# First weight slabs in pieces, the softplus on GpSimd, and the last key squares ahead of the root

### Which function is being tuned?

```python
def even_mixer(xn, h0, conv_buf, attend, w_in, gq, gk, sb_bias, w_conv, b_conv, w_r, b_r, w_i, b_i, lam, w_out):
    proj = xn @ w_in                       # xn = rmsnorm(x) * g_mix
    q, k, v, xb, gb = jnp.split(proj, [W_A, 2 * W_A, 3 * W_A, 3 * W_A + W_B], axis=-1)
    q = rmsnorm(q.reshape(b, t, H_A, HD_A), gq)
    k = rmsnorm(k.reshape(b, t, H_A, HD_A), gk)
    o_a = attend(q, k, v, sb_bias)         # stick-breaking attention, 8 heads of 64
    xc, new_buf = causal_dwconv(xb, conv_buf, w_conv, b_conv)
    h, h_last = rglru(xc, h0, w_r, b_r, w_i, b_i, lam)
    o_b = h * jax.nn.gelu(gb)
    return jnp.concatenate([o_a, o_b], axis=-1) @ w_out, ...

def rglru(xc, h0, w_r, b_r, w_i, b_i, lam):
    r = jax.nn.sigmoid(xf @ w_r + b_r)     # per head block of 64
    i = jax.nn.sigmoid(xf @ w_i + b_i)
    log_a = -C_LRU * r * jax.nn.softplus(-lam)
    a = jnp.exp(log_a)
    u = jnp.sqrt(-jnp.expm1(2.0 * log_a)) * (i * xf)
    u = u.at[:, 0].add(a[:, 0] * h0)
    _, h = lax.associative_scan(_lin_combine, (a, u), axis=1)

# layer 0: even_mixer, then conv_ffn; layer 1: chunked token mixing, then conv_ffn (D 1024, FF 3072)
```

### What does the change do?

1. Of slabs 0 and 1, the first 256 columns (contraction tiles 0 and 1) are loaded by transfers of their own, behind the first window tile; the remaining 768 columns follow behind the second window tile. VectorE makes the high and low parts of both pieces first. It makes the high part of the rest of slab 0 behind the second window tile, and ScalarE that of slab 1.
2. TensorE's passes over each of the contraction tiles 0 to 6 now run high-high and low-high for both output tiles, and then the two passes with the window's low part. The sums of squares are split: two cuts ahead of the second tile's last contraction tile, the third cut behind it.
3. The adding of squares on VectorE runs one tile later, with the two steps that negate lambda ahead of the last of them. Of the softplus, VectorE keeps the reciprocal; the polynomial behind it runs on GpSimd.
4. ScalarE rounds the last key tile's squares ahead of the third square root of the recurrence; before, this came behind that root and a head scale.

```diff
@@ -72,6 +72,7 @@
 SLABS = SLAB_DOWN1 + 3 * KT
 SPLIT = SLAB_Q
 FIRST_SLABS = 2
+PIECE = 2 * P
 
 PAR = {}
 for _name, _n in (("g_mix", 16), ("g_ffn", 16), ("b_conv", 4), ("w_conv", 16), ("b_r", 4), ("b_i", 4), ("lam", 4),
@@ -144,13 +145,27 @@
         self.whole_loaded = [sem(f"whole_slab_loaded{r}") for r in range(WHOLE)]
         self.hi_ready, self.lo_dve, self.lo_pool, self.part_used = (
             sem(n) for n in ("slab_hi_ready", "slab_lo_ready_dve", "slab_lo_ready_pool", "slab_of_tile_used"))
+        self.piece_in = [sem(f"first_piece{n}_in") for n in range(FIRST_SLABS)]
+        self.piece_hi, self.piece_lo = sem("first_piece_hi"), sem("first_piece_lo")
         self.last_use = slab_uses()
         self.next = dict(act=1, dve=0, pool=FIRST_SLABS)
 
     def load(self, sp, n):
         if n >= RING:
             self.wait_raw_free(sp, n - RING)
-        sp.dma_start(self.raw[:, n % RING, :], self.slabs[n]).then_inc(self.loaded[n % RING], 16)
+        first = PIECE if n < FIRST_SLABS else 0
+        sp.dma_start(self.raw[:, n % RING, first:D], self.slabs[n][:, first:D]).then_inc(self.loaded[n % RING], 16)
+
+    def load_piece(self, sp, n):
+        sp.dma_start(self.raw[:, n, 0:PIECE], self.slabs[n][:, 0:PIECE]).then_inc(self.piece_in[n], 16)
+
+    def split_piece(self, dve, n):
+
+        dve.wait_ge(self.piece_in[n], 16)
+        dve.tensor_copy(self.hi[:, n, 0:PIECE], self.raw[:, n, 0:PIECE]).then_inc(self.piece_hi, 1)
+        dve.wait_ge(self.piece_hi, n + 1)
+        dve.tensor_tensor(self.lo[:, n, 0:PIECE], self.raw[:, n, 0:PIECE], self.hi[:, n, 0:PIECE].bitcast(F32),
+                          ALU.subtract).then_inc(self.piece_lo, 1)
 
     def wait_lo(self, eng, n):
 
@@ -180,7 +195,7 @@
 
     def split_first_hi(self, dve):
         dve.wait_ge(self.loaded[0], 16)
-        dve.tensor_copy(self.hi[:, 0, :], self.raw[:, 0, :]).then_inc(self.hi_ready, 1)
+        dve.tensor_copy(self.hi[:, 0, PIECE:D], self.raw[:, 0, PIECE:D]).then_inc(self.hi_ready, 1)
 
     def split_hi(self, act, upto):
         for n in range(self.next["act"], min(upto + 1, SPLIT)):
@@ -191,14 +206,15 @@
                 act.wait_ge(self.hi_ready, 1)
             if n >= RING:
                 self.wait_used(act, n - RING)
-            act.activation(self.hi[:, r, :], self.raw[:, r, :], ACT.Copy).then_inc(self.hi_ready, 1)
+            first = PIECE if n < FIRST_SLABS else 0
+            act.activation(self.hi[:, r, first:D], self.raw[:, r, first:D], ACT.Copy).then_inc(self.hi_ready, 1)
             self.next["act"] = n + 1
 
     def _split_lo(self, eng, who, upto, cols, done):
         for n in range(self.next[who], min(upto + 1, SPLIT)):
             r = n % RING
             eng.wait_ge(self.hi_ready, n + 1)
-            part = slice(0, D) if n < FIRST_SLABS else cols
+            part = slice(PIECE, D) if n < FIRST_SLABS else cols
             eng.tensor_tensor(self.lo[:, r, part], self.raw[:, r, part], self.hi[:, r, part].bitcast(F32), ALU.subtract
                               ).then_inc(done, 1)
             self.next[who] = n + 1
...
@@ -471,6 +487,9 @@
             for k in range(KT):
                 sp.dma_start(x_raw[:, k, :], dram["x"][:, k, :]).then_inc(x_in[k], 16)
                 if k == 0:
+                    w.load_piece(sp, 0)
+                    w.load_piece(sp, 1)
+                elif k == 1:
                     w.load(sp, 0)
                     w.load(sp, 1)
             sp.dma_start(par[:, GAINS:], dram["par"][:, GAINS:]).then_inc(par_in, 16)
@@ -541,26 +560,34 @@
 
                 for k in range(KT):
                     pe.wait_ge(xw_hi, k + 1)
-                    for j in range(2):
-                        if j and k == KT - 1:
-                            window_sums()
-                        for s, (wt_, part) in enumerate(passes(j, k)):
-                            if k == 0 and s == 0:
-                                pe.wait_ge(w.hi_ready, j + 1)
-                            elif k == 0 and s == 1:
-                                w.ready(pe, j)
-                            elif j == 0 and s == 2:
-                                pe.wait_ge(xw_lo, k + 1)
-                            for c, (a, b) in enumerate(CUT):
-                                mm = pe.matmul(banks.out(("x", j, c))[:, 0:b - a], wt_, xw[:, k, part, a:b],
-                                               start=k == 0 and s == 0, stop=k == KT - 1 and s == 2)
-                                if k == KT - 1 and s == 2:
-                                    banks.fill(mm, ("x", j, c))
-
-            def window_sums():
+                    last = k == KT - 1
+                    order = [(j, s) for j in range(2) for s in range(3)] if last else [(0, 0), (0, 1), (1, 0), (1, 1), (0, 2),
+                                                                                       (1, 2)]
+                    for j, s in order:
+                        wt_, part = passes(j, k)[s]
+                        if k == 0 and s == 0:
+                            pe.wait_ge(w.piece_hi, j + 1)
+                        elif k == 0 and s == 1:
+                            pe.wait_ge(w.piece_lo, j + 1)
+                        elif k == 2 and s == 0:
+                            pe.wait_ge(w.hi_ready, j + 1)
+                        elif k == 2 and s == 1:
+                            w.ready(pe, j)
+                        elif j == 0 and s == 2:
+                            pe.wait_ge(xw_lo, k + 1)
+                        if last and (j, s) == (1, 0):
+                            window_sums(0, 2)
+                        for c, (a, b) in enumerate(CUT):
+                            mm = pe.matmul(banks.out(("x", j, c))[:, 0:b - a], wt_, xw[:, k, part, a:b],
+                                           start=k == 0 and s == 0, stop=last and s == 2)
+                            if last and s == 2:
+                                banks.fill(mm, ("x", j, c))
+                window_sums(2, 3)
+
+            def window_sums(first, end):
                 pe.wait_ge(const_in, 16 * 4)
                 pe.wait_ge(sq_added, KT - 1)
-                for c, (a, b) in enumerate(CUT):
+                for c, (a, b) in list(enumerate(CUT))[first:end]:
                     banks.wait_free(pe, ("sum", c))
                     banks.fill(pe.matmul(banks.out(("sum", c))[:, 0:b - a], ones[:, :], sums[:, a:b], start=True,
                                          stop=True), ("sum", c))
@@ -953,14 +980,14 @@
             for k in range(KT):
                 act.wait_ge(x_in[k], 16)
                 act.activation(xw[:, k, 0, :], x_raw[:, k, :], ACT.Copy, scale=column("g_mix", k)).then_inc(xw_hi, 1)
-                if k == 0:
-                    w.split_hi(act, 1)
                 if k >= 3:
                     act.wait_ge(sq_added, k - 2)
                 act.activation(sums[:, :] if k == 0 else squares[:, k % 2, :], x_raw[:, k, :], ACT.Square
                                ).then_inc(sq_ready, 1)
                 act.activation(xn_own[:, k, :], x_raw[:, k, OWN:WIN], ACT.Copy, scale=column("g_mix", k)
                                ).then_inc(own_ready, 1)
+                if k == 1:
+                    w.split_hi(act, 1)
             w.split_hi(act, 3)
             act.wait_ge(minus_lam, 2)
             act.activation(sp_steps[:, 2, :], sp_steps[:, 1, :], ACT.Exp, scale=-1.0).then_inc(exp_lam, 1)
@@ -993,9 +1020,9 @@
             k_squares(3)
             lru_sigmoids(2)
             lru_decay(2)
+            k_squares_hi(3)
             lru_root(2)
             head_scales("ks", 2)
-            k_squares_hi(3)
             q_squares()
 
             head_scales("ks", 3)
@@ -1156,12 +1183,40 @@
                                         in_offset=bass.IndirectOffsetOnAxis(ap=page_rows[:, 0:1], axis=0)
                                         ).then_inc(pages_gathered, 16)
 
+            o = Steps(pool, pool_steps)
+            y, ay, ex, s, s2, p = (sp_steps[:, k, :] for k in range(6))
+
+            def softplus():
+
+                pool.wait_ge(reciprocal_ready, 1)
+                o.did(pool.tensor_tensor(s, ex, s2, ALU.mult))
+                o.after()
+                o.did(pool.tensor_tensor(s2, s, s, ALU.mult))
+                o.after()
+                o.did(pool.tensor_scalar(p, s2, 1.0 / 17, 1.0 / 15, ALU.mult, ALU.add))
+                for c in (13, 11, 9, 7, 5, 3, 1):
+                    o.after()
+                    o.did(pool.tensor_tensor(p, p, s2, ALU.mult))
+                    o.after()
+                    o.did(pool.tensor_scalar(p, p, 1.0 / c, None, ALU.add))
+                o.after()
+                o.did(pool.tensor_tensor(p, p, s, ALU.mult))
+                o.did(pool.tensor_tensor(y, y, ay, ALU.add))
+                o.after()
+                o.did(pool.tensor_scalar(y, y, 0.25, None, ALU.mult))
+                o.after()
+                o.did(pool.tensor_tensor(p, p, y, ALU.add))
+                o.after()
```

(66 more changed lines are left out.)

### What does the profiler show before the change?

How to read it: one execution, slowest core, us unless ns; L and a number is a source line. 1 busy time by engine, 2 the same in 40 slices (tenths; PEclk the granted TensorE clock), 3 DMA queues, 4 the chain that set the end, 5 groups by cost and what they waited for, 6 DMA issues and landing times.

```text
span 568.8 us, 10597 instructions; the slowest of 8 cores (565.8 to 568.8 us)
## 1 busy us (share of the span) xinstructions
PE 546.7 (96%) x4349; PEld 516.1 (91%) x4349; DVE 237.9 (42%) x543; ACT 224.2 (39%) x386; POOL 80.4 (14%) x152
## 2 busy tenths in 40 slices
PE   2999999999999988999999999999999999999998
PEld 2988998988686747999999999999999999999998
DVE  2989573865446475133333320011722333333000
ACT  4953628689698465242212210132424222221000
POOL 0040222232121000111111110000011111111000
PEclk9999999999899999999999999999999999999999
DMA  8933012140566499998998888887779998888850
GB/s 218 323 122 112 2 37 75 38 158 29 222 244 235 141 274 326 290 333 274 265 292 271 285 279 281 288 281 260 233 224 268 300 318 303 284 279 277 281 172 16
DMA packets 37968, 126.72 MB, mean 223 GB/s; under 512 B 4640, under 2 KB 7968, under 8 KB 37408
## 3 DMA queue, kind: packets, MB, share of 16 engines
q1 hardware_dynamic: 37632, 121.85, 65.9%
q0 software_dynamic: 288, 4.19, 1.9%
HBM read 119.00 MB, written 7.02 MB: 222 GB/s over the span
## 4 chain that ended last, share of the span: by engine, by line
PE 80%; ACT 6%; DVE 4%; issue 3%; SPq 3%; DMA 2%; POOL 1%; ACTq 0%; DVEq 0%; POOLq 0%
PE psum L761 58%; PE psum L575 7%; PE psum L614 7%; DMA slab_raw<-slabs 2%; PE psum L659 1%; SPq L472 1%; PE psum L725 1%; PE psum L708 1%; ACT lru_i L890 1%; SPq L481 1%; ACT weights_by_key L1043 1%; PE psum L738 1%; PE psum L696 1%; DVE xc_then_h L1299 1%; PE psum L629 1%
## 5 line engine op out<-in xcount | busy, mean ns | idle before, releaser
L761 PE MATMUL psum<-xn_a,slab_whole 128*128 128x138 f32 (+1 forms) x1536 | 181.8, 281 | 0.0
L761 PEld LDWEIGHTS psum<-xn_a,slab_whole 128*128 128x128 f32 x1536 | 181.4, 190 | 0.0
L761 PE MATMUL psum<-hidden,slab_whole 128*128 128x138 f32 x768 | 90.6, 281 | 0.0
L761 PEld LDWEIGHTS psum<-hidden,slab_whole 128*128 128x128 f32 x768 | 90.4, 190 | 0.0
L575 PE MATMUL psum<-xn_window_split,slab_hi 128*128 128x344 f32 (+1 forms) x288 | 69.6, 321 | 0.7 <-DVE xb_padded L1279 0.7
L1091 ACT ACTIVATE gate_conv<-gate_padded,params 128x142 f32<-128x142 f32 x48 | 24.3, 505 | 95.6 <-DVE gate_padded L1538 95.6
L1525 DVE TENSOR_TENSOR x_residual<-x_residual,psum 128x138 f32<-128x138 f32 (+1 forms) x32 | 9.6, 299 | 106.4 <-PE psum L761 106.4
L1535 DVE TENSOR_TENSOR gate_padded<-psum,rms_scale_own 128x132 f32<-128x132 f32 (+1 forms) x48 | 14.2, 295 | 92.3 <-PE psum L761 87.1
L575 PEld LDWEIGHTS psum<-xn_window_split,slab_hi 128*128 128x128 f32 x288 | 50.3, 189 | 2.0 <-issue 1.1
L575 PE MATMUL psum<-xn_window_split,slab_lo 128*128 128x344 f32 (+1 forms) x144 | 46.3, 322 | 0.0
L614 PE MATMUL psum<-slab_hi,xn_window_split 128*128 128x512 f32 x128 | 42.8, 409 | 0.0
(11 more groups left out here) (201 smaller groups left out, 683.3 us busy)
## 6 DMA issues: line engine op xcount, KB each, us to landing
slab_whole<-slabs SPq DMA_DIRECT2D x176, 512.0 KB, 4.9
slab_raw<-slabs SPq DMA_DIRECT2D x20, 512.0 KB, 5.0
x_window<-x SPq DMA_DIRECT2D x8, 517.0 KB, 12.0
k_pages_of_sequence<-slab_raw SPq DMA_DIRECT2D x1, 2048.0 KB, 7.0
v_pages_of_sequence<-slab_raw SPq DMA_DIRECT2D x1, 2048.0 KB, 7.6
k_pages<-k_pages_of_sequence SPq DMA_DIRECT2D x1, 2048.0 KB, 9.7
v_pages<-v_pages_of_sequence SPq DMA_DIRECT2D x1, 2048.0 KB, 13.6
out_cv<-v_tokens_odd SPq DMA_DIRECT2D x2, 512.0 KB, 7.1
```

The lines of the kernel that those rows point to most:

```text
L761: mm = pe.matmul(out[:, first:T], w.whole_block(n + r, k), src[:, r * KT + k, first:T], start=start and r == 0 and i == 0, stop=stop and last)
```

### How long did it take before?

| | |
|---|---|
| time, median of 3 runs | 571.13 us (570.37 to 571.21) |
| time of the profiled execution | 570.7 us |
| its span on the slowest core (6) | 568.8 us (all cores 565.8 to 568.8) |
| busy: TensorE matmul / VectorE / ScalarE / GpSimd | 546.7 / 237.9 / 224.2 / 80.4 us |
| chain that ended last | TensorE 80%, ScalarE 6%, VectorE 4%, issue 3%, SyncE's queue 3% |
| first matmul starts | 10.20 us |

### Did it help?

Change in run time: -0.66%.

The changed kernel took 567.36 us, median of 8 runs, beside 571.17 us for the kernel before: a ratio of 0.9934 with a 95% interval of 0.9911 to 0.9957, or 3.8 us (2.5 to 5.1). The forecast was 566.4 us, range 564.0 to 569.3. The profiled execution took 565.6 us, its slowest core 563.8 us, and the eight cores 562.0 to 563.8 us.

What follows compares the result with a forecast made beforehand. TensorE, busy 96% of the span, was taken as the bound; removed waits summed as 1.6 + 1.0 + 0.7 + 2.5 - 0.5 = 5.3 us, taken as 4.7, giving 566.4 us, range 564.0 to 569.3.

Steps and rivals of the forecast that it cites:

- the attention stage: Attention stage, partly paced by ScalarE and VectorE: may not pass on all of the last 2 us; 5.3 taken as 4.7.
- The start: First matmul and first passes: smaller pieces and new pass order remove TensorE's waits, 0.85 + 0.8, about 1.6 us.
- the first matmul no longer waiting for a whole slab: Start: with 128 KB pieces the slab's high part should be there before the first normed tile at 9.33 us; 0.85 us.
- two waits for low parts: Start: weight loads no longer wait 0.41 us for the slab's low part and 0.42 us for the tile's; 0.8 us.
- The sums and the softplus: Third column sum's 1.0 us wait for ScalarE and the 0.7 us bank wait behind VectorE's softplus both go.
- GpSimd's polynomial: Softplus on GpSimd: roughly 25 small steps delay its slab splits some 7 us, but key tile 0 uses those only later.
- The key squares: Last key sums: TensorE's 2.5 us wait for GpSimd vanishes once the squares are rounded ahead of the root.
- the later root: Root and third recurrence come 1.05 us later, which may cost 0.5 us at the last gates.

### Why the total was forecast well, and which steps were not

**The main cause.** The change gains 3.8 us because TensorE, which was busy for 96% of the span, waits less in the first 150 us; over the span its idle time is 1.5 to 3.6 us shorter on the single cores. By the medians of the eight cores its lead is 1.2 us at the column sums, 2.1 us at x tile 3, 2.8 us at the last key sums and 3.3 us at the last gates. That lead reaches the end; the median span is 3.5 us shorter. The forecast had taken 0.6 us off for the attention stage, which did not come: the lead is still 3.3 us at the second group of head outputs.

**How the total came out.** The forecast added 1.6 us at the start, 1.7 us at the sums and in x tile 2, and 2.0 us at the last key sums. Measured, these are 1.2, 0.95 and 0.7 us on the median core, 2.8 us in place of 5.3. Another 0.5 us came in behind the key sums, where fewer cores fell to the lower clock. The forecast did not have that, and it may be chance; so part of the nearness of the total is luck.

**The start: half of the step failed.** Forecast were 0.85 us from the first matmul no longer waiting for a whole slab, and 0.8 us from two waits for low parts. The first came: on core 6, the slowest before, the matmul starts 9.46 us into the span, with the window tile landing at the same time as before, instead of 10.20 us (1.3 us earlier by the medians). The second did not show. The medians of the eight cores for the first matmul and for the column sums lie 24.2 us apart before and 24.4 us after, though nothing stands idle between the first passes any more; on the single cores it is 23.9 to 24.9 us before and 23.7 to 24.9 us after, so a gain of a few tenths could hide there. The first matmuls run slowly in both kernels, about 0.29 us each instead of 0.16: three take 1.07 us as late as 3.8 us behind the first, in the rows

```profile
11.35 1.07 PE L581 MATMUL psum<-xn_window_split,slab_hi 128*128 128x346 f32 x3
...
12.21 1.06 PE L581 MATMUL psum<-xn_window_split,slab_lo 128*128 128x346 f32 x3
```

of the changed kernel, core 6. Filling the gaps moved matmuls into this slow stretch. That this is why the 0.8 us are missing is a reading of the rows, not an experiment.

**The sums and the softplus: right on the core it was read from, and more than it seemed.** Forecast were 1.7 us, from a wait of 1.0 us for ScalarE at the third column sum and one of 0.7 us for a bank behind VectorE's softplus. On core 6, where those waits were read, the lead grows by 2.2 us from the column sums to the gates behind x tile 2; on the median core by 0.95 us up to x tile 3, since five of the eight cores had no wait at the third sum. What the forecast did not see is that this part carries the start. With the new start but the softplus left on VectorE, TensorE came 1.3 us earlier to the sums and then waited 1.3 to 2.8 us for ScalarE, which waited for VectorE to negate lambda. VectorE came to that only behind the last adding of squares, two slab splits and a step on the biases, without a pause; and that kernel kept the adding one tile later, which put the last adding 1.1 us further back. On six of the eight cores TensorE's clock fell, and x tile 3 started 1.8 us later than before. With the softplus part alone the stretch from the sums to x tile 3 was 16.64 us, the same as with both, instead of 17.59 us. The two parts are worth 2.1 us together only because the second, which negates lambda ahead of the last adding, takes away the wait into which the first runs.

**GpSimd's polynomial: harmless, as forecast, but longer.** The forecast was some 7 us of delay for GpSimd's slab splits, at 0.2 us per small step. The 23 steps took 10.7 us on every core: the first 15 took 0.20 to 0.28 us each, one every 0.3 us, and six of the last eight 0.5 to 1.3 us, on core 6 between 41.8 and 47.8 us, beside VectorE's long steps of the convolution and of two slab splits. Even so TensorE shows no wait for a key slab.

**The key squares: the step that failed.** Forecast were 2.5 us, less 0.5 us for the later root. The wait was taken to hang on GpSimd alone. Moving the squares ahead of the root brought GpSimd's result almost 6 us ahead of its use, and yet TensorE waited 0.6 to 2.7 us on each of the eight cores, 2.5 us on core 6, as before. The sums needed GpSimd's squares and also the banks that VectorE frees with gate tiles 0 and 1. On core 6 gate tile 0 was out at 141.55 us before, only 1.7 us ahead of the squares (143.21 us). And the late root has its price right here: the gate tiles come behind the third recurrence, 5.3 us behind the root's end in both kernels, and the root now ends 20.97 us behind the start of q tile 0 instead of 20.02 us. So the second condition moved back by 0.95 us while the first moved ahead, and 0.7 us is what was left at the sums: from q tile 0 to the sums every core took 27.36 to 27.39 us before and 26.67 to 26.73 us after. When VectorE took the gate tiles out earlier the wait was gone; when the squares alone were moved back, GpSimd's wait returned, and with it the 27.36 us. The forecast had looked for the price of the late root at the last gates, and TensorE shows no wait there.

**What made up for it.** Behind the wait at the key sums some cores fall to the lower clock. Core 6 before, windows (us, PE busy, granted clock, DMA share, GB/s):

```profile
144.00:148.00 4.00, 4.00 (x14) 0.57 0.28 70
```

and the same core after:

```profile
144.00:148.00 4.00, 4.00 (x32) 1.00 0.83 328
```

Before, five of the eight cores fell there, after it three, and core 6 alone gained 1.5 us of its 5.2 us so, between value block 1 and the last gates. A shorter wait may explain it, but before, two cores with waits of 3.0 and 3.3 us did not fall, and core 6 with 2.5 us did; with 2.5 us on core 6 in both kernels it may as well be chance, and no run settles it.

**What stays open.** How much device time the move of the squares is worth: on a chip with less clock the changed kernel took 613.66 us and the one with the squares moved back 613.80 us, within the spread. On the four cores of that chip that did not set the device time, the median span was 592.9 us and 594.5 us.

### What carries over to other kernels?

A wait that the profile puts down to one engine is only the last of several conditions: ask where the next one stands (here the bank that VectorE frees, 1.7 us ahead of the squares) and whether the change itself moves it (here back by 0.95 us) before the whole wait is counted as a gain. Time that one engine wins is kept only if what it waits for next moves up in the other engine's queue too (here the negated lambda, behind VectorE's slab splits); otherwise it comes back as a wait, and a wait of some microseconds on TensorE can cost its clock as well.

### What did the runs show of the hardware that was not expected?

In the kernel with the new start alone, behind an idle stretch of 2.6 us, TensorE's granted clock fell to a mean of 0.57 for 4 us, near the lower level of 1.2 GHz, and three matmuls took 1.34 and 1.07 us instead of 0.64. The Trainium skill (TensorE: Matmul & The Clock Gate, "Part 1: The HAM clock gate") says that the clock is throttled by default and activity releases it; the trace agrees in kind, with 0.57.

On the two chips of the experiments the granted clock was 0.81 in whole stretches of dense work on all cores. Two rows of the changed kernel there, core 4 (columns as in the last windows):

```profile
120.00:128.00 8.00, 8.00 (x60) 0.81 0.52 160
...
300.00:400.00 100.00, 100.00 (x748) 0.87 0.82 245
```

The same kernel on the chip of the first comparison, core 0:

```profile
300.00:400.00 100.00, 100.00 (x849) 1.00 0.92 274
```

The mean of 0.87 mixes stretches at 0.81 with others at the full clock. The Trainium skill (TensorE: Matmul & The Clock Gate, "Seeing it yourself") describes a peak-current limit of 13/16 (81.2%) once three cores of a die run dense matmuls. The 0.81 agrees; the chip of the first comparison, with all eight cores just as dense, shows 1.00, so there the measurement differs and decides.

A VectorE step on 128 x 1 elements (`h_term`) took 2.00 us instead of 0.15 us in the changed kernel, core 6. It started at 132.04 us, inside GpSimd's pass over the squares (131.89 to 134.03 us), and ended with it, at 134.04 us. The Trainium skill (SBUF — State Buffer, "Who interferes with whom") says that a VectorE instruction with two SBUF inputs contends with a GpSimd instruction that reads SBUF; the row agrees. The step took 1.98 to 2.00 us on every core of each kernel traced with the squares ahead of the root, and 0.15 us on every core with them moved back. The price was hidden here: VectorE waited for the root until 134.2 us anyway.
